# Gate rows of a mixer layer: two 64-column halves of TensorE and sixteen small transfers in place of two full blocks and two transfers

**Profile.** How to read it: one execution, slowest core, us unless ns; L and a number is a source line. 1 busy time by engine, 2 the same in 40 slices (tenths; PEclk the granted TensorE clock), 3 DMA queues, 4 the chain that set the end, 5 groups by cost and what they waited for, 6 DMA issues and landing times.

```text
span 258.5 us, 5128 instructions; the slowest of 8 cores (254.1 to 258.5 us)
## 1 busy us (share of the span) xinstructions
PE 210.0 (81%) x1646; PEld 113.6 (44%) x1646; DVE 160.3 (62%) x331; ACT 136.1 (53%) x235; POOL 86.7 (34%) x112
## 2 busy tenths in 40 slices
PE   0006188989999999999989999999998999998840
PEld 0003144446544645445435455465444455654410
DVE  0010813377719422577579886978578888878795
ACT  0036020387838126528448554583668688778532
POOL 7930000000000006332356497797355234233100
PEclk9999569799999999999999999999999999999995
DMA  5999999999999401991110573999999942045404
GB/s 133 180 184 163 163 170 242 241 175 314 172 208 163 74 35 15 159 159 39 41 43 0 112 136 56 238 234 168 219 187 144 153 113 85 18 158 203 192 3 164
DMA packets 18362, 36.56 MB, mean 141 GB/s; under 512 B 3933, under 2 KB 5152, under 8 KB 18336
## 3 DMA queue, kind: packets, MB, share of 16 engines
q0 software_dynamic: 12448, 21.52, 50.2%
q1 hardware_dynamic: 5616, 13.66, 17.5%
q10 hardware_dynamic: 272, 1.05, 1.8%
HBM read 47.26 MB, written 5.77 MB: 205 GB/s over the span
## 4 chain that ended last, share of the span: by engine, by line
PE 56%; DMA 16%; DVE 13%; issue 7%; POOL 4%; ACT 3%; DVEq 0%; ACTq 0%; POOLq 0%
PE psb L507 52%; DMA arena<-wmod 16%; DVE arena L999 3%; PE psb L768 3%; DVE arena L1137 1%; DVE arena L1232 1%; POOL arena L1302 1%; ACT arena L826 1%; DVE arena L1249 1%; POOL arena L1373 1%; POOL arena L1371 1%; DVE arena L1285 1%; DVE arena L1263 1%; PE psb L717 1%; POOL arena L1356 1%
## 5 line engine op out<-in xcount | busy, mean ns | idle before, releaser
L507 PE MATMUL psb<-arena 128*128 128x512 bf16 (+8 forms) x1310 | 192.5, 305 | 37.9 <-ACT arena L810 20.6
L507 PEld LDWEIGHTS psb<-arena 128*128 128x128 bf16 (+3 forms) x1310 | 95.3, 98 | 128.9 <-issue 61.4
L955 ACT ACTIVATE arena<-psb 128x1024 bf16<-128x1024 f32 x32 | 31.4, 1021 | 6.5 <-PE psb L507 6.4
L1336 POOL MEMSET arena<- 128x1024 bf16 x3 | 2.7, 951 | 81.5 <-PE psb L507 81.5
L999 DVE TENSOR_TENSOR arena<-arena 128x512 f32<-128x512 f32 (+1 forms) x32 | 15.3, 550 | 13.4 <-ACT arena L819 13.4
L826 ACT ACTIVATE arena<-arena 128x256 bf16<-128x256 f32 (+1 forms) x21 | 12.8, 681 | 20.7 <-DVE arena L1022 19.2
L1363 POOL TENSOR_TENSOR arena<-arena 128x512 f32<-128x512 f32 x12 | 15.8, 1330 | 11.6 <-DVE arena L1129 11.6
L1347 POOL TENSOR_TENSOR arena<-arena 128x512 bf16<-128x512 f32 (+1 forms) x12 | 13.2, 1109 | 18.5 <-DVE arena L1115 18.5
L768 PE MATMUL psb<-arena 128*128 128x129 bf16 x256 | 18.2, 220 | 1.3 <-ACT arena L955 1.3
L768 PEld LDWEIGHTS psb<-arena 128*128 128x128 bf16 x256 | 15.1, 98 | 5.6 <-issue 4.0
L1373 POOL TENSOR_TENSOR arena<-arena 128x4 f32<-128x4 f32 x13 | 13.6, 1047 | 1.9
(11 more groups left out here) (112 smaller groups left out, 243.9 us busy)
## 6 DMA issues: line engine op xcount, KB each, us to landing
arena<-wmod POOLq DMA_DIRECT2D x6, 1024.0 KB, 22.6
arena<-win POOLq DMA_DIRECT2D x6, 1024.0 KB, 32.3
arena<-xtm SPq DMA_DIRECT2D x6, 512.0 KB, 4.0
arena<-xT POOLq DMA_DIRECT2D x4, 512.0 KB, 44.0
arena<-xT POOLq DMA_DIRECT2D x2, 1024.0 KB, 56.3
arena<-wout POOLq DMA_DIRECT2D x2, 1024.0 KB, 11.0
yp<-arena SPq DMA_DIRECT2D x4, 512.0 KB, 3.6
arena<-wab POOLq DMA_DIRECT2D x2, 544.0 KB, 36.4
```

The lines of the kernel that those rows point to most:

```text
L507: return nc.tensor.matmul(out, lhsT=lhsT, rhs=rhs, start=start, stop=stop)
L955: a.activation(out=E[n % 4], in_=psb2(it), func=AF.Exp, scale=SCALE_ATT).then_inc(EV[it][0], 1)
```

**Timings so far.**

- time, median of 3 runs: 258.95 us (258.26 to 259.36)
- the profiled execution's own time: 259.59 us
- span of its slowest core (core 1); all cores: 258.5 us; 254.1 to 258.5 us
- TensorE busy, matmuls: 210.0 us (81%)
- VectorE, ScalarE, GpSimd busy: 160.3 us (62%), 136.1 us (53%), 86.7 us (34%)
- VectorE in the slices from 210 to 252 us: 7 to 8 tenths busy
- chain that ended last: PE, DMA, DVE, issue, POOL, ACT: 56%, 16%, 13%, 7%, 4%, 3%
- matmuls with 64 stationary columns (128*64, 128x128): 64 records, 2.6 us busy

**Task.**

```python
def adaln_params(cvec, w_mod_l, b_mod_l):
    m = jnp.einsum('...d,de->...e', jax.nn.silu(cvec), w_mod_l) + b_mod_l
    shift, scale, gate = jnp.split(m, 3, axis=-1)          # gate: 1024 columns
    return shift, scale, gate
...
xp = xp + gt * merge_heads(o_gla, o_diff, gate, ..., w_out[l])           # gt from c_ctx
xs = xs + gt[:, None, :] * merge_heads(o_gla, o_diff, gate, ..., w_out[l])  # gt from c
y_prompt = rmsnorm(xp, final_gain)
y_sample = rmsnorm(xs, final_gain)
```

**Patch.** The item `gr` is there once instead of twice. `csb` holds 32 copies of each vector instead of 64, so one stationary block has 64 columns; the matmuls for the first 512 gate columns write partitions 0 to 63 of one PSUM bank, those for the second 512 write partitions 64 to 127 of the same bank, and the two alternate. The number of matmuls stays 16. VectorE evicts the bank in one addition into a staging tile `grow`, where each of the four groups of 32 partitions holds one gate row's half. Sixteen transfers of 32 partitions and 2 KB a partition spread them into `gt_bc`, instead of two of 64 partitions and 4 KB. The one `gr` stands where the second one stood, and it waits for both blocks of weights. The bias comes in two transfers of 64 partitions.

```diff
-        ("av", 1, 2, 0), ("ap", 1, 2), ("av", 1, 3, 0), ("qk", 2, 0, 1), ("ap", 1, 3), ("qk", 2, 0, 2), ("gr", 0), ("av", 2, 0, 0), ("av", 2, 0, 1),
-        ("hs", 0, 1), ("hs", 1, 1), ("qk", 2, 0, 3), ("gr", 1), ("hp", 0, 1), ("qk", 2, 0, 4), ("av", 2, 0, 2), ("qk", 2, 0, 5), ("qk", 2, 1, 0),
+        ("av", 1, 2, 0), ("ap", 1, 2), ("av", 1, 3, 0), ("qk", 2, 0, 1), ("ap", 1, 3), ("qk", 2, 0, 2), ("av", 2, 0, 0), ("av", 2, 0, 1),
+        ("hs", 0, 1), ("hs", 1, 1), ("qk", 2, 0, 3), ("gr", 0), ("hp", 0, 1), ("qk", 2, 0, 4), ("av", 2, 0, 2), ("qk", 2, 0, 5), ("qk", 2, 1, 0),
...
-        bmod_g = t.take([128, D], F32)
-        csb = t.take([128, 8, 2, 64], BF16)
+        bmod_g = t.take([128, 512], F32)
+        grow = t.take([128, 512], F32)
+        csb = t.take([128, 8, 2, 32], BF16)
...
                 elif k == "gr":
-                    nb = it[1]
                     P.wait_ge(sem("csb"), 2)
-                    wb, s, v = wslot(("mod", 4 + nb))
-                    P.wait_ge(s, v)
+                    gate_w = [wslot(("mod", 4 + nb)) for nb in range(2)]
+                    for _, s, v in gate_w:
+                        P.wait_ge(s, v)
                     for kc in range(8):
-                        ins = mm(psb(it), csb[:, kc].rearrange("p i c -> p (i c)"), wb[:, kc, :], kc == 0, kc == 7)
+                        for nb in range(2):
+                            ins = mm(psb(it)[nb * 64:(nb + 1) * 64], csb[:, kc].rearrange("p i c -> p (i c)"), gate_w[nb][0][:, kc, :], kc == 0, kc == 7)
...
                 elif k == "gr":
-                    sl_ = slice(it[1] * 512, (it[1] + 1) * 512)
-                    V.wait_ge(sem("d_bmod"), 16)
-                    for i in range(2):
-                        rows = slice(i * 64, (i + 1) * 64)
-                        ins = v.tensor_tensor(out=gt_bc[i][rows, sl_], in0=psb(it)[rows, :], in1=bmod_g[rows, sl_], op=ALU.add)
-                    ins.then_inc(EV[it][0], 1)
+                    V.wait_ge(sem("d_bmod"), 32)
+                    v.tensor_tensor(out=grow, in0=psb(it), in1=bmod_g, op=ALU.add).then_inc(EV[it][0], 1)
                 elif k == "w8":
-                    V.wait_ge(sem("d_gt"), 32)
+                    V.wait_ge(sem("d_gt"), 256)
...
                     for i in range(2):
-                        q.dma_start(out=gt_bc[i][64 - 64 * i:128 - 64 * i], in_=gt_bc[i][64 * i:64 * i + 64]).then_inc(sem("d_gt"), 16)
+                        for nb in range(2):
+                            for n in range(4):
+                                q.dma_start(out=gt_bc[i][32 * n:32 * n + 32, nb * 512:(nb + 1) * 512],
+                                            in_=grow[64 * nb + 32 * i:64 * nb + 32 * i + 32]).then_inc(sem("d_gt"), 16)
```

More of the change, by code:

```diff
@@ L1197, in dve @@
                         for i in range(2):
-                            v.tensor_copy(out=csb[:, :, i, :], in_=cs[:, :, i:i + 1].to_broadcast([128, 8, 64])).then_inc(sem("csb"), 1)
+                            v.tensor_copy(out=csb[:, :, i, :], in_=cs[:, :, i:i + 1].to_broadcast([128, 8, 32])).then_inc(sem("csb"), 1)
                 elif k == "hs":
@@ L1430, in sp @@
                     S_.wait_ge(*EV[("oA",)])
-                    q.dma_start(out=bmod_g, in_=bmod_d.partition_broadcast(128)).then_inc(sem("d_bmod"), 16)
+                    for nb in range(2):
+                        q.dma_start(out=bmod_g[64 * nb:64 * nb + 64], in_=bmod_d[nb * 512:(nb + 1) * 512].partition_broadcast(64)).then_inc(sem("d_bmod"), 16)
                     S_.wait_ge(sem("khat"), 9)
```

**Predicted.** TensorE and VectorE were taken to set the end in turn. A first-reader delay of some 2.5 us, about 1 us of it absorbed by VectorE's idle time, left some 1.5 us of loss: 260.4 us, range 257.4 to 262.8 us.

**Outcome.** New time over old: 1.0213, so slower.

The kernel takes 264.3 us (264.26 and 264.34; before 258.67 us, median of 4 runs): 1.0213 times as long, 95% interval 1.0182 to 1.0244. Two of its four timed executions (290.5 and 287.5 us) are left out: in each, two cores ran at a mean granted clock of 0.84 to 0.86.

What follows compares the result with a forecast made beforehand.

Steps and rivals of the forecast that it cites:

- a late first reader of the gate rows: On VectorE: the reader, at 212.17 us before without waiting, now waits for rows complete at 212.8 to 216.7 us.
- the halved block: Gate block: 1.89 us go on TensorE if the 64-column halves run side by side, nothing if one after the other.
- the length of sixteen issues: On SyncE's queue: sixteen transfers issued in a row take 5.3 to 9.3 us, the last issued between 210.8 and 214.7 us.
- The lower price: On SyncE: 0.33 us to issue one transfer, taken from another transfer of that queue.
- The upper one: On SyncE: 0.58 us to issue one transfer, from the two old transfers that took 1.16 us.
- The other term: After the last issue: about 2 us to land, an estimate, half of the 4.0 us of the larger copies.
- The delay of the reader: On VectorE: first reader 0.6 to 4.5 us later, some 2.5 us, and everything behind it on VectorE with it.
- 1 us was to be taken up by VectorE's idle time: Behind the reader: VectorE is 7 to 8 tenths busy, so its idle time absorbs about 1 us; some 1.5 us stay.
- The wait for the second block of weights: Before the gate block: the single gate item needs both weight blocks; the second is there only at 202.8 us.
- the eviction: On VectorE: the gate block's eviction ends near 205.4 us, 1.2 us before the old transfers were issued at 206.67.
- the saving: Gate block: 1.89 us less on TensorE if halves run side by side, some 2.1 us less on VectorE's evictions.

**Why the prediction was wrong.**

The forecast was a slowdown by a late first reader of the gate rows: 260.4 us, at most 262.8. The direction and the path were right; the size was not, and 264.3 us lies outside the range.

- **The main cause.** The sixteen small transfers are issued one after the other by one engine, and the gate rows are complete only when the last has landed. They took 11.14 us to issue on core 6 where two had taken about 1.16. With the old gate block kept, and the copies made in sixteen transfers of one megabyte in all, the kernel took 266.67 us (1.0259 times the time before); with the new gate block and the same megabyte in eight transfers it took 260.48 us (1.003), in four 259.47 us (1.0013). In these last two the rows held a mixture of the two gate vectors; the rest was as in the change. So it is the number of issues, not the bytes and not the halved block.
- **The step that failed first: the length of sixteen issues.** It was put at 5.3 to 9.3 us, from 0.33 us for a transfer of 128 partitions out of HBM and 0.58 us for one of the old copies of 64 partitions. The lower price did not apply: on core 6 every one of the new issues took 0.58 us or more. The upper one was half of the old pair's 1.16 us, of which 0.54 us was the first issue, 0.04 us the step to the second and 0.58 us the second. In the row of sixteen it was 0.63 us from one to the next, 10.1 us in all, and two issues of 1.24 and 1.02 us add about 1.1. The middle of the range, 7.3 us, was 3.8 us short. The other term, about 2 us from the last issue to landing, was right (2.02 us).
- **The delay of the reader.** It was put at 2.5 us, within 0.6 to 4.5. Counted on core 6, the slowest after the change, from the start of 24 matmuls that stand ahead of the gate rows in both kernels, the reader began at 20.64 us before (209.64 less 189.00) and at 26.81 us after (215.24 less 188.43): 6.2 us later, 3.7 us more than forecast, about what the issues took more.
- **The step that failed second: 1 us was to be taken up by VectorE's idle time.** It was not. From the reader's start to the end it took 46.3 to 48.2 us over the eight cores before (median 46.5) and 47.0 to 48.3 us after (median 47.5): nothing was made up, and about 1 us came on top. On core 6 the end came 7.5 us later, counted from the 24 matmuls, more than the reader's 6.2 us. The kernel's time rose by less, 5.6 us: the slowest core before was another, core 1, where these matmuls began 2.5 us later (191.53 us) than on core 6.
- **The lowered clock.** The forecast had no term for it. TensorE, with 5.51 us of no work, found its granted clock lowered to a mean of 0.64, and the 34 matmuls behind took 7.52 instead of 5.04 us. With the pause filled by 20 idle matmuls they took 5.04 us on most cores, and from the reader to the end it was 0.7 us less in the median; but the time was 265.54 us against 265.85 us beside it, no measurable difference. So the lower clock is shown in the stretch; that it adds to the time is not.
- **What was right: the halved block.** The 16 matmuls of 64 columns ran side by side: on core 6 they took 1.93 us, about as long as the eight of one old block (1.89 us). The Trainium skill, in TensorEngine Tiling (Array Packing), section When to Use Tiling, has it that a stationary side of 64 columns allows two column tiles; this trace agrees, with 1.93 us for two halves. The wait for the second block of weights came as forecast too (1.07 us on core 6), and the eviction ended 1.1 us earlier than the old second one, counted as above (14.0 against 15.1 us); 1.2 us had been said.
- **Where the saving went.** Not even without the loss does it show: in four transfers the kernel was at 1.0013 (0.9979 to 1.0047). On its slowest core TensorE, that much earlier, waited 1.26 us for the gate weights and 2.18 us for the output weights, for which the kernel before waited 0.15 us on its core 6. On two cores almost as slow the first reader did not wait for the gate rows at all; there TensorE waited 1.99 and 2.46 us for the gate weights, and at a lowered clock the gate block and four other matmuls took 3.35 and 3.67 us instead of 2.24. So the wait for both blocks of weights can cost more than the halved block saves. This is a reading of the trace; no run loaded those weights earlier.

**What to carry to other kernels.**

Where one reader waits for a set of transfers, count the issues: here each took about 0.63 us of one engine's time, whether it moved 64 or 128 KB, so fewer and larger transfers were worth more than what the halved block saved on the compute engines. The Trainium skill, in DMA: Bandwidth & Descriptors, section Rules for kernel authors, says to merge many small transfers into one large one; the runs agree, with 260.48 us for eight transfers and 264.3 to 266.7 us for sixteen of the same megabyte. And before halving the work of an engine, look at what it would wait for next: here the next weights were still on their way.

**What the runs showed of the hardware.**

- The issue of a transfer between two places in SBUF mostly took 0.58 to 0.59 us, and it did not shrink with the transfer: 32 partitions of 2 KB took 0.59 us (median over the eight cores), 64 partitions 0.59, 128 partitions 0.61. In the kernel after, 12 of 128 issues took 1.0 to 1.9 us. Another transfer of the same queue, out of HBM (128 partitions), took 0.33 us. Why the two differ was not tried.
- A pause of TensorE of 5.5 us was followed by a stretch with a mean granted clock of 0.64 on core 6, in which 34 matmuls took 7.52 us instead of 5.04.
- After a wait of 2.39 us for weights, 20 matmuls took 3.88 us on one core and 2.24 us on another of the same execution; the granted clock was 0.56 on the mean on the first and 1.00 on the second. What parts the two was not tried.
